# Gathering the u and v halves of an expert row apart, with a refill of each half of its own

### What is the reference?

```python
eidx = jnp.take_along_axis(cidx, sel, axis=-1)      # 128 tokens x 8 heads x 16
g = jax.nn.softmax(top_s, axis=-1)
u = u_tab[eidx]                                     # rows of 1024 float32
act = jax.nn.gelu(jnp.einsum("thkd,td->thk", u, xb).astype(jnp.float32))
coef = (g * act).astype(xb.dtype)
return jnp.einsum("thk,thkd->td", coef, v_tab[eidx])
```

### What does the change do?

A table row of 2048 elements is seen as two rows of 1024. VectorE makes two lists of indices, 2e for u and 2e+1 for v. GpSimd issues two indirect DMAs a slot, each of 128 rows of 4 KB and each with its own wait: the u half for the dot of six slots before, the v half for that slot's matmuls. Each half has its own semaphore of arrival; VectorE waits for the u half, TensorE now waits for the v half.

```diff
--- before.py
+++ after.py
@@ -232,7 +232,9 @@
         gexp = sb("gexp", [2, TOPK])
         gsum = sb("gsum", [2, 2])
         gc = sb("gc", [3, SLOTS])
-        idc = sb("idc", [3, SLOTS], I32)
+        idc = sb("idc", [2, TOPK])
+        idu = sb("idu", [3, SLOTS], I32)
+        idv = sb("idv", [3, SLOTS], I32)
         zt = sb("zt", [8])
         ge = sb("ge", [8])
         coef = sb("coef", [8])
@@ -301,6 +303,7 @@
         idx_ready = sem("idx_ready")
         h2_ready = sem("h2_ready")
         gat = [sem(f"gathered{r}") for r in range(RING)]
+        gatv = [sem(f"gathered_v{r}") for r in range(RING)]
         dots = sem("dots")
         egelu = sem("egelu")
         coefs = sem("coefs")
@@ -323,6 +326,7 @@
 
         w_in_v = w_in.rearrange("(c p) n -> p c n", p=P)
         w_out_v = w_out.rearrange("(c p) n -> p c n", p=P)
+        halves = experts.rearrange("e (k d) -> (e k) d", k=2)
         w_q_v = w_q.rearrange("(c p) n -> p c n", p=P)
 
         def piece_rows(k):
@@ -440,11 +444,17 @@
                     pool.wait_ge(idx_ready, ROUND_BASE[f] + k // per + 1)
                     pool.sem_inc(pool_held, 1)
                 if s >= RING:
+                    pool.wait_ge(dots, s - RING + 1)
+                    pool.sem_inc(pool_held, 1)
+                nc.gpsimd.indirect_dma_start(ring[:, s % RING, 0:D], None, halves,
+                                             bass.IndirectOffsetOnAxis(ap=idu[:, IDX_PLACE[t], k:k + 1], axis=0)
+                                             ).then_inc(gat[s % RING], 16)
+                if s >= RING:
                     pool.wait_ge(vdone, s - RING + 1)
                     pool.sem_inc(pool_held, 1)
-                nc.gpsimd.indirect_dma_start(ring[:, s % RING], None, experts,
-                                             bass.IndirectOffsetOnAxis(ap=idc[:, IDX_PLACE[t], k:k + 1], axis=0)
-                                             ).then_inc(gat[s % RING], 16)
+                nc.gpsimd.indirect_dma_start(ring[:, s % RING, D:2 * D], None, halves,
+                                             bass.IndirectOffsetOnAxis(ap=idv[:, IDX_PLACE[t], k:k + 1], axis=0)
+                                             ).then_inc(gatv[s % RING], 16)
 
         @block.vector
         def _(v):
@@ -696,8 +706,11 @@
                 st.after()
                 st.step(V.tensor_reduce(e12[:].rearrange("p h e k -> p (h e k)"), eqm, AX_X, ALU.add))
                 st.after()
-                st.gives(V.scalar_tensor_tensor(out=by_unit(idc, f, r), in0=e12[:, :, 0], scalar=float(P),
-                                                in1=e12[:, :, 1], op0=ALU.mult, op1=ALU.add), idx_ready,
+                st.step(V.scalar_tensor_tensor(out=idc[:], in0=e12[:, :, 0], scalar=float(P), in1=e12[:, :, 1],
+                                               op0=ALU.mult, op1=ALU.add))
+                st.after()
+                st.step(V.tensor_scalar(by_unit(idu, f, r), idc[:], 2.0, None, ALU.mult))
+                st.gives(V.tensor_scalar(by_unit(idv, f, r), idc[:], 2.0, 1.0, ALU.mult, ALU.add), idx_ready,
                          ROUND_BASE[f] + r + 1)
 
             def weights(f, r):
@@ -1109,6 +1122,7 @@
             def weigh(s):
                 if s % SLOTS == 0 and s:
                     t.wait_ge(y_taken, s // SLOTS)
+                t.wait_ge(gatv[s % RING], 16 * (s // RING + 1))
                 t.wait_ge(diags, s + 1)
                 for j in range(2):
                     ins = T.matmul(accY[:, j], diag[:, s % DIAGS], ring[:, s % RING, D + j * 512:D + (j + 1) * 512],
```

### Where does the old version spend its time?

The page is one execution under the profiler, slowest core; times in us unless marked ns, Lnnn a source line. Parts: engine busy times, 40 slices in busy tenths (PEclk is TensorE's granted clock), DMA queues, the critical chain, the costliest instruction groups (busy, mean ns, idle before and its releaser), DMA issues.

```text
span 1950.8 us, 17109 instructions
## 1 busy us (share of the span) xinstructions
PE 1635.0 (84%) x4420; PEld 780.5 (40%) x4420; DVE 1145.4 (59%) x2651; ACT 802.7 (41%) x2324; POOL 868.8 (45%) x667
## 2 busy tenths in 40 slices
PE   6699979888888888799979978888888777777776
PEld 5484534334344443255433434444444222222222
DVE  1255676455777786745355455777777745444444
ACT  3424563333434443543474243444444434333333
POOL 2012333464343343442344345334344474777774
PEclk9799999899999999999989989989999999999999
DMA  9369999999999999999999999999999999999997
GB/s 355 115 247 411 377 382 381 369 413 387 404 383 387 410 391 399 404 379 369 385 378 371 387 384 395 417 364 393 389 383 395 411 422 396 421 421 421 420 422 294
DMA packets 128050, 742.87 MB, mean 381 GB/s; under 512 B 13168, under 2 KB 13424, under 8 KB 46032
## 3 DMA queue, kind: packets, MB, share of 16 engines
q0 software_dynamic: 92832, 672.60, 85.3%
q1 hardware_dynamic: 32064, 65.57, 9.2%
q10 hardware_dynamic: 3056, 3.61, 0.5%
HBM read 738.72 MB, written 3.01 MB: 380 GB/s over the span
## 4 chain that ended last, share of the span: by engine, by line
PE 35%; DMA 23%; POOL 15%; issue 14%; ACT 7%; DVE 5%; ACTq 0%; POOLq 0%; DVEq 0%
DMA ring<-experts,idc 23%; PE accY L1114 19%; POOL ring L445 15%; PE pq L1092 6%; PE pb L981 3%; PE pb L973 3%; PE pb L996 2%; PE pb L989 2%; DVE ring L716 1%; ACT diag L925 1%; ACT coef L920 1%; ACT L918 1%; DVE e L697 1%; DVE pick L694 1%; ACT ge L918 1%
## 5 line engine op out<-in xcount | busy, mean ns | idle before, releaser
L1114 PE MATMUL accY<-ring,diag 128*128 128x512 f32 x2560 | 1243.3, 626 | 275.3 <-ACT diag L925 261.4
L445 POOL DMA_INDIRECT ring<-experts,idc x640 | 858.7, 1342 | 1050.4 <-PE accY L1114 778.0
L716 DVE CUSTOM_DVE_ANT_0 ring<-ring,h 128x1024 f32<-128x1024 f32 x640 | 779.2, 1223 | 689.3 <-DMA ring<-experts,idc 687.0
L1114 PEld LDWEIGHTS accY<-ring,diag 128*128 128x128 f32 x2560 | 474.0, 196 | 995.9 <-ACT diag L925 543.9
L918 ACT ACTIVATE ge<-zt 128x1 f32<-128x1 f32 x640 | 129.3, 202 | 1001.5 <-DVE zt L716 1000.1
L925 ACT ACTIVATE diag<-ident,coef 128x128 f32<-128x128 f32 x640 | 256.8, 401 | 24.5 <-PE accY L1114 3.6
L920 ACT ACTIVATE coef<-ge,gc 128x1 f32<-128x1 f32 x640 | 188.5, 295 | 20.8
L1092 PE MATMUL pq<-h2T,wbuf 128*128 128x256 f32 (+1 forms) x768 | 148.3, 350 | 0.8 <-ACT h2T L886 0.8
L1092 PEld LDWEIGHTS pq<-h2T,wbuf 128*128 128x128 f32 x768 | 129.7, 196 | 30.1 <-issue 17.2
L973 PE MATMUL pb<-hT,wbuf 128*128 128x256 f32 (+1 forms) x384 | 72.7, 351 | 2.0 <-ACT hT L795 2.0
L973 PEld LDWEIGHTS pb<-hT,wbuf 128*128 128x128 f32 x384 | 64.4, 197 | 10.8 <-ACT hT L795 2.6
(11 more groups left out here) (147 smaller groups left out, 683.5 us busy)
## 6 DMA issues: line engine op xcount, KB each, us to landing
wbuf<-w_q SPq DMA_DIRECT2D x12, 2048.0 KB, 16.2
wbuf<-w_in SPq DMA_DIRECT2D x11, 2048.0 KB, 21.3
ring<-experts,idc POOLq DMA_INDIRECT x640, 9.8
wbuf<-w_out SPq DMA_DIRECT2D x4, 2048.0 KB, 17.7
ring<-w_out SPq DMA_DIRECT2D x2, 2048.0 KB, 20.0
xt<-x_all SPq DMA_DIRECT2D x5, 512.0 KB, 13.5
y_all<-xt ACTq DMA_DIRECT2D x5, 512.0 KB, 8.9
ring<-w_in SPq DMA_DIRECT2D x1, 2048.0 KB, 24.9
```

The lines of the kernel that those rows point to most:

```text
L445: nc.gpsimd.indirect_dma_start(ring[:, s % RING], None, experts, bass.IndirectOffsetOnAxis(ap=idc[:, IDX_PLACE[t], k:k + 1], axis=0)).then ...
L716: V.tensor_tensor_reduce(out=ring[:, s % RING, 0:D], in0=ring[:, s % RING, 0:D], in1=h2[:], scale=1.0, scalar=0.0, op0=ALU.mult, op1=ALU.a ...
L1114: ins = T.matmul(accY[:, j], diag[:, s % DIAGS], ring[:, s % RING, D + j * 512:D + (j + 1) * 512], start=s % SLOTS == 0, stop=s % SLOTS == ...
```

### How long did it take before?

| | |
|---|---|
| median of 3 runs | 1952.23 us (1945.75 to 1955.0) |
| the profiled execution: its time, its span | 1953.0 us, 1950.8 us |
| granted clock of TensorE, mean | 0.963 |
| busy, TensorE | 1635.0 us, 84% |
| busy, VectorE | 1145.4 us, 59% |
| busy, GpSimd | 868.8 us, 45% |
| busy, ScalarE | 802.7 us, 41% |
| moved by DMA | 742.87 MB, mean 381 GB/s |
| idle time of GpSimd before its gathers | 1050.4 us, of it 778.0 us ended by the matmuls of `accY` |

### What did the forecast say?

The prediction took the kernel as bound by its DMA engines and, after the change, by GpSimd: 80 us in the middle and 120 us in the last stage, about 200 us together, the packets' 57 us hidden; 2155 us, range 2010 to 2330.

### What happened to the run time?

Change in run time: +6.3%.

The changed kernel took 2075.0 us (median of 4 runs, 2068.73 to 2082.13) against 1951.65 us: ratio 1.0635, 95% interval [1.0611, 1.0659], slower by about 123 us. The profiled execution took 2069.31 us, its span is 2067.6 us. Bytes moved (743 MB), TensorE's work (1642.6 us busy) and its granted clock (0.959) are as before; GpSimd's busy time rose from 868.8 to 1398.2 us.

A forecast was written before the change was run, and what follows sets the result against it.

The forecast's parts named there:

- The kernel is bound by its DMA engines: Where the change acts: engines 98% busy from 120 to 1490 us, full at 416 GB/s in the last stage.
- An earlier refill is worth 0 us: Refill of u: the dot waits for the landing, so an earlier refill finds no free engine; 0 us.
- More packets cost 57 us, hidden under GpSimd's: Gather queue: 81,920 more packets at 0.011 us fixed each over 16 engines, 57 us, hidden under GpSimd's about 200 us.
- A half gather costs GpSimd as much as a whole one: GpSimd's issue: half the bytes but as many rows, so two gathers need 2 x 1.24 = 2.48 us a slot before stalls.
- In the middle 3.0 to 3.1 us a slot: Middle stretch: two gathers, each with a stall of 0.26 us, give 3.0 to 3.1 us a slot against 2.93.
- Its 80 us for this stretch: Middle stretch: 480 slots x 0.17 us of added GpSimd time, 80 us.
- In the last stage one dot costs 0.5 to 1.0 us, 3.1 to 3.3 us a slot: Last stage: one dot a slot stalls GpSimd's gathers 0.5 to 1.0 us, giving 3.1 to 3.3 us against 2.5.
- The last stage's term: Last stage: 160 slots x 0.75 us of added GpSimd time, 120 us.
- The added VectorE instruction costs under 10 us: VectorE: the added instruction in 20 rounds costs under 10 us.
- The sign: Whole kernel: slower, chance 0.94; faster by over 0.5% 0.03, within 0.5% 0.03.
- the issue cost: GpSimd: 0.94 us a gather and 0.30 us to the next, 2.48 us a slot for two.

The follow-up runs named there:

- both together gave 27 us: The changed kernel with the dot over 128 columns only and v's gather fetching 2 KB rows: 2048.25 us, ratio 1.0487.

### Why the time came out where it did, and which steps of the prediction held

The change makes the kernel slower because GpSimd issues two gathers a slot instead of one, and an issue costs it 0.85 to 0.94 us plus a pause of 0.30 us whatever the gather moves; waits that come with the second gather add about as much again. The main evidence: with a second gather of 16 rows of 64 bytes, and TensorE's wait for it, added to the kernel before with its 8 KB rows kept, the kernel took 2086.67 us (ratio 1.0665 [1.0625, 1.0705]), as much as the change itself (2075.0 us, 1.0635).

That cost has two parts of like size. The first is GpSimd's time. With one gather a slot and two memsets on GpSimd (fills of a tile that nobody reads) that bring its time a slot to 2.75 us, the kernel took 2014.1 us, 3.3% more (about 62 us). GpSimd was busy only 45% of the time before, but 2.75 us is longer than the 2.5 us that a slot took in the last stage, and in the stages before it leaves nearly nothing with which to catch up after a wait. The second part is what the second gather adds beyond its time on GpSimd: 1.0665 against 1.0326, about 66 us. In the changed kernel it shows as waits of over 1 us begun when the matmuls that free the place were over by the records: 9 of them in slots 480 to 640, 27 us in sum, and 38 over the whole kernel, 90 us in sum. The records of the matmuls' semaphore show its increments late and in bursts where most of these waits end (32 of the 33 bursts are followed within 1 us by a gather that had waited). ScalarE waits for the same increments: in 8 of the 9 it starts the diagonal matrix that needs them 0.71 us before GpSimd goes on. So they were late in fact, and not only in the records.

Why they come late isn't shown. The traces of these kernels also lack many semaphore records, and whether the recording takes part in the delay was not tried. Nor is it shown that the second gather alone brings the delay. All kernels with bursts also make TensorE wait for the second gather; the kernel with the memsets has neither that wait nor a second gather. With two gathers of 64 rows of 8 KB, whose arrival VectorE and not TensorE waits for, there were no bursts, but that kernel took 3183.43 us and leaves GpSimd idle for 2 us a slot. A second gather without TensorE's wait at the full pace was not run.

There are two smaller terms. The early refill of u gives time back: with both halves refilled at the old time the kernel took 2100.54 us, ratio 1.0745 [1.0701, 1.0789], so it is worth about 21 us. The 4 KB rows cost at most a little: between that kernel and the one with the second gather of 16 short rows, both with the old refill, lie 0.8%, some 16 us, and their intervals just touch. The sum, 3.3 + 3.4 + 0.8 - 1.1 = 6.4%, is the measured one, but as it is made of differences of the same runs it is a bookkeeping and no proof.

Point by point, as the prediction put it:

- "The kernel is bound by its DMA engines" before: held for the last stage (slots 480 to 640, with no dense work beside them). With the dot shortened to 128 columns the kernel before got only 1.9% faster, and a slot there took 2.52 us as before, at 1.00 DMA share and 413 GB/s.
- "An earlier refill is worth 0 us": missed. It was worth 21 us. The likely reason, which no run isolates: once GpSimd sets the pace a wait for the matmuls is on the path, and the u gather no longer meets it.
- "More packets cost 57 us, hidden under GpSimd's": the direction held. The trace's packet records give a median of 159 ns for 4 KB and 309 ns for 8 KB, so 9 ns a row and 46 us for 81,920 rows if the engines were the bound; by the means, 172 and 323 ns, it is 21 ns and 107 us. They were not the bound, though their share stayed at 97 to 98%: with v's rows cut to 2 KB the DMA share fell to 0.82 to 0.84 and the time was 2089.41 us, no less than the changed kernel's.
- "A half gather costs GpSimd as much as a whole one": held, 0.94 us and 0.30 us.
- "In the middle 3.0 to 3.1 us a slot": held as a number, 3.02 to 3.06 us, but by luck, as two misses cancelled. The prediction doubled the hold of 0.26 us (the time by which a dot lengthens a gather) for two gathers; measured were 0.31 us a slot for both together, and 0.22 us of waits that it did not have. Its 80 us for this stretch also took the upper end, 3.10 - 2.93 us.
- "In the last stage one dot costs 0.5 to 1.0 us, 3.1 to 3.3 us a slot": this is the step that was mis-sized. By its own terms 2.48 us and 0.5 to 1.0 us of holds are 3.0 to 3.5 us. Measured were 0.23 us of holds, 0.17 us of waits and 2.88 to 2.90 us a slot. A dot holds only a gather that begins while it runs, until 1.1 us after its start. In the kernel before 130 of the last 160 gathers began 0.05 to 0.2 us into a dot, as the place came free at about that time; with two gathers back to back most begin ahead of a dot or near its end. The last stage's term was 120 us; by 0.38 us for 160 slots it was about 60. The difference is about 60 of the 80 us between the forecast 2155 us and 2075.0.
- "The added VectorE instruction costs under 10 us": the change adds two VectorE instructions a round, and no run measured them apart.
- Holds are also not what the cost hangs on: with the dot cut to 128 columns the changed kernel took 2050.8 us, 24 us less, though GpSimd then needed only 2.5 us a slot: waits of 0.40 us a slot stood where the holds had been. With v's rows cut to 2 KB it was the reverse, 0.43 us of holds and hardly a wait. The sign and the issue cost held, and 2075.0 us lies in the forecast range, but half of the mechanism behind the time, the late waits, was not in the prediction.

On the holds, the Trainium skill's "SBUF — State Buffer", section "Who interferes with whom", says that a VectorE instruction with two SBUF inputs contends with a GpSimd instruction that reads SBUF and not with one that only writes it. The traces agree on both. The dot has two SBUF inputs and the gather reads its indices from SBUF: one begun in the dot's first 1.0 us ends 2.04 us after the dot's start instead of taking 0.94 us. A memset only writes: 531 ns in the mean, beside a dot or not.

### What carries over to other kernels?

Count gathers, not bytes: an indirect gather is a fixed piece of GpSimd's time (0.94 us and a pause of 0.30 us here for 128 rows of 8 KB or of 4 KB, and still 0.85 us for 16 rows of 64 bytes), so splitting one to free its parts sooner has to earn more than that; here the sooner refill earned 21 us and the split cost some 140. Judge a busier engine by its time per turn of the loop against the loop's period, and by what is left to catch up with, not by its share of the span: GpSimd at 45% had no room for a second gather. When the relief of one suspected bound moves nothing, relieve the suspects together before calling them two equal bounds: here both together gave 27 us, and so pointed at a third.

### What did the runs show of the hardware that was not expected?

- An indirect gather's time on GpSimd hardly depends on its rows: 0.85 us for 16 (in over half of them), 0.89 to 0.90 for 64, 0.94 for 128.
- The dot holds a gather only if the gather begins during it; the gather then ends 2.04 us after the dot's start. A gather begun ahead of the dot runs on undisturbed at 0.94 us.
- 128 rows gathered as two transfers into partitions 0 to 63 and 64 to 127 moved 230 GB/s with the DMA engines full, against 416 GB/s for one transfer into all 128, and the kernel took 3183.43 us.
- With a second gather a slot that TensorE waits for, increments of the matmuls' semaphore come late and in bursts of up to four (33 bursts in the changed kernel), and waits on it, of GpSimd and of ScalarE, end with them. With one gather and as busy a GpSimd there are none, nor with two gathers of 64 rows that VectorE waits for, at a slower pace.
- When one kind of delay was relieved another took its place: 0.23 us of holds and 0.17 us of waits a slot in the changed kernel, 0.02 and 0.40 with a short dot, 0.43 and 0.02 with 2 KB rows for v. Why the sum stays is open.
